# One decoder layer on eight cores: input tiles loaded ahead, output stores per block, and the memory projection moved into the first pass's attention

## The chip, the cores and the metric

One Trainium2 chip, eight cores, each running the same program on its own share of the batch: one prompt sequence of 2,048 tokens and 16 sample sequences of 8 tokens. The metric is the device time in microseconds (us) of the slowest core; less is better.

## The reference

A hybrid decoder layer on prompt and sample rows with the same weights, model width 1,024, feed-forward width 2,816, 4 attention heads over 256 memory tokens:

```python
def layer_forward(x, conv_buf, lru_h, pool_buf, mem_k, mem_v, pos0, p):
    x = x + 0.5 * swiglu(rmsnorm(x, p['ffn1_norm']), ...)
    h = rmsnorm(x, p['mix_norm'])
    proj = h @ p['w_in']
    u_lru, gate, u_pool = jnp.split(proj, [LRU_WIDTH, 2 * LRU_WIDTH], axis=-1)
    u_conv, conv_buf = causal_conv(u_lru, conv_buf, p['conv_w'], p['conv_b'])
    hs, lru_h = rglru(u_conv, lru_h, ...)
    y_lru = jax.nn.gelu(gate) * hs
    y_pool, pool_buf = pool_mixer(u_pool, pool_buf, pos0, p['pool_w'], p['pool_scale'])
    x = x + jnp.concatenate([y_lru, y_pool], axis=-1) @ p['w_out']
    x = x + cross_attend(rmsnorm(x, p['xattn_norm']), mem_k, mem_v, p['xattn_wq'], p['xattn_wo'])
    x = x + 0.5 * swiglu(rmsnorm(x, p['ffn2_norm']), ...)
    return x, conv_buf, lru_h, pool_buf
```

For the prompt, `mem_k` and `mem_v` are `rmsnorm(mem) @ wk` and `rmsnorm(mem) @ wv`, and both are outputs too. The layer's result goes through a last RMSNorm and is the main output.

## The kernel before

Each core keeps the rows transposed: `xT` holds the 1,024 features on partitions and chunks, and up to 1,152 tokens as columns. The tokens go in two passes (L801): pass 0 takes prompt tokens 0 to 1,023 as two sub-blocks of 512 columns, pass 1 the other 1,024 prompt tokens and a third sub-block of the 128 sample rows. Each pass runs in this order: load the tiles, norm 0, feed-forward 1, the mixer (sub-block by sub-block), the attention, norm 4, feed-forward 2, norm 5 in place, store the tiles.

- **Loading** (L810 to L826): tiles of 128 tokens x 1,024 floats (512 KB) come by DMA from SyncE's queue (SP) into one of two buffers `stg`. TensorE (PE) transposes the two halves of a tile, four 128x128 blocks each, into PSUM, and ScalarE (ACT) copies each half into `xT` (L824).
- **Storing** (L845 to L862): the same the other way. TensorE transposes two halves of a tile (L855), ScalarE copies both into a `stg` buffer (L858), SP stores it (L861). Loads and stores share the two `stg` buffers.
- **`norm`** (L356): 8 squares on ScalarE (L361), 8 matmuls with a constant for the mean over features (L366), the square root on ScalarE (L370), a reciprocal on VectorE (DVE, L372) and 8 multiplications there (L379, or L375 where `xT` is overwritten).
- **The memory projection** (L390 to L456) is at the program's start, ahead of all tiles: load the 256 memory rows (1,024 KB, L396), transpose them (L406), norm them (L417 to L425), and multiply by `wk` and `wv`, 192 matmuls of 256 columns through `mmgroup` (L252). Keys and values stay in `kT` and `Vb` and are also stored from `kst` and `vst`.
- **Weights** come through a ring of six buffers (`ringload`, L234): GpSimd (POOL) issues each slab in program order as soon as its buffer has been read.
- **`regA`** is one scratch region of 19,456 words per partition, used in turn by the memory projection, the feed-forward (its first 12,672 words), the mixer and the attention. Between users stands `ra_barrier` (L231), a small VectorE memset that waits for all readers of the key "RA".

Nothing reorders the work. `Prog.add` (L40) records each operation with the keys it reads and writes, `build` (L78) derives the semaphore waits, and each engine runs its operations in the order in which they were added. In `norm`, the `Sqrt` of one sub-block is added ahead of the next sub-block's squares, so this is their order on ScalarE:

```python
for (sbi, c0, Wd) in sbs:
    norm(5, c0, Wd, xk(sbi), hk(sbi), inplace=True)
for (dst, col, sbi) in otiles:
```

Of the kernel before, what the change touches and what calls it, by code (L numbers as in the profile page):

```python
# [10 lines left out]
ALU = mybir.AluOpType  # L11
# [130 lines left out]
def build_nc():  # L142
# [27 lines left out]
    with contextlib.ExitStack() as es:  # L170
# [60 lines left out]
        def ra_barrier():  # L231
            P.add("dve", lambda e: e.memset(bar[:, 0:1], 0.0), writes=["RA", "bar"])
# [153 lines left out]
        def hk(sbi):  # L386
# [8 lines left out]
        P.stage(2)  # L395
        P.add("sp", lambda e: e.dma_start(out=mstage, in_=mem.rearrange("(a p) c -> p a c", p=128)),  # L396
              reads=["RA"], writes=["mstage"], dma="mstage")
        for mc in range(2):
            for half in range(2):
                b = bank("mm")  # L400

                def emit(e, mc=mc, half=half, b=b):
                    last = None
                    for cc in range(4):
                        c = half * 4 + cc
                        last = e.transpose(psb[b][:, cc * 128:(cc + 1) * 128], mstage[:, mc, c * 128:(c + 1) * 128], ident_f[:])  # L406
                    return last
                P.add("pe", emit, reads=["mstage", "ident_f", "RA"], writes=[PS(b)])
                P.add("act", lambda e, mc=mc, half=half, b=b: e.copy(
                    memT[:, half * 4:half * 4 + 4, mc * 128:(mc + 1) * 128],  # L410
                    psb[b][:, :].rearrange("p (c m) -> p c m", c=4)),
                    reads=[PS(b), "RA"], writes=[("memTc", half * 4 + cc) for cc in range(4)])
        mkeys_in = [("memTc", c) for c in range(8)]
        mTk = [("mT", c) for c in range(8)]
        def mem_norm():
            for c in range(8):
                P.add("act", lambda e, c=c: e.activation(mT[:, c, :], memT[:, c, :], AF.Square),  # L417
                      reads=[mkeys_in[c], "RA"], writes=[mTk[c]])
            b = 6
            mmgroup(psb[b][:, 0:256], [(onesm_b[:], mT[:, c, :]) for c in range(8)], reads=mTk + ["onesm_b", "RA"], bnk=b)  # L420
            P.add("act", lambda e: e.activation(rstd[0][:, 0:256], psb[b][:, 0:256], AF.Sqrt, bias=epsc[:, 0:1]),
                  reads=[PS(b), "epsc"], writes=[("rstd", 0)])
            P.add("dve", lambda e: e.reciprocal(rstd[0][:, 0:256], rstd[0][:, 0:256]), reads=[("rstd", 0)], writes=[("rstd", 0)])
            for c in range(8):
                P.add("dve", lambda e, c=c: e.scalar_tensor_tensor(mT[:, c, :], memT[:, c, :], gains[:, 3, c:c + 1],  # L425
# [496 lines left out]
```

How the kernel before makes its waits and increments, by code:

```python
                def body(eng):  # L102
# [8 lines left out]
                                key, val = ("d", p.dma), p.dma_cnt  # L111
                            else:
                                key, val = ("e", p.eng), p.idx
                            if val > need.get(key, 0):
                                need[key] = val
                        for key, val in need.items():
                            if waited.get(key, 0) >= val:
                                continue
                            waited[key] = val
                            sem = dsem[key[1]] if key[0] == "d" else esem[key[1]]
                            eng.wait_ge(sem, val)
                        ins = op.emit(eng)
                        if op.dma is not None:
                            if isinstance(ins, (list, tuple)):
                                assert len(ins) == op.n_dma
                                for x in ins:
                                    x.then_inc(dsem[op.dma], 16)
                            else:
                                assert op.n_dma == 1
                                ins.then_inc(dsem[op.dma], 16)
                        elif op.sig:
                            ins.then_inc(esem[ename], 1)
```

## Time and profile before

| what | value |
|---|---|
| median of 2 runs | 1983.15 us (1982.3 to 1983.99) |
| the profiled execution | 1982.57 us |
| its span on the slowest core (first to last instruction) | 1980.7 us |
| spans of the eight cores | 1974.6 to 1980.7 us |
| TensorE busy | 1545.9 us, 78% of the span |
| VectorE, ScalarE, GpSimd busy | 34%, 26%, 11% |
| granted TensorE clock, mean of core 0 | 0.872 of full speed |

The profile is one execution on the slowest core. Time stands in microseconds from the span's start. "PE" is TensorE's matmul, "SPq" and "POOLq" are DMA issues of SyncE and GpSimd. The chain that ended last is followed back from the last instruction: each piece is the operation, transfer or issue time for which the next one waited. In a timeline row the first number is the start, the second the length, and "x8" the number of instructions merged. Lengths of TensorE are modelled, so its starts are read rather than its busy time. The 1.9 us between span and time of the execution lie around the span.

### The profile page before, as it was taken

What the parts mean: (1) busy time and instruction counts of PE and PEld (TensorE: products, weight loads), DVE (VectorE), ACT (ScalarE), POOL (GpSimd) and SP (SyncE); (2) the same over time, 40 slices, a digit from 0 to 9 for tenths busy, and PEclk for the clock granted to TensorE, in tenths of its full rate; (3) what the DMA queues carried; (4) which work ended last, traced back from release to release, by engine and by line L of the source; (5) the groups of instructions that cost most, each with busy time, mean ns of one, the idle gap of its engine ahead of it and who ended that gap; (6) DMA issues with size and microseconds to landing.
All of it is one profiled execution on the core that took longest, in us unless ns stands there. A gap on an engine that the chain in (4) does not pass through costs nothing.

```text
span 1980.7 us, 23808 instructions; the slowest of 8 cores (1974.6 to 1980.7 us)
## 1 busy us (share of the span) xinstructions
PE 1545.9 (78%) x8564; PEld 771.7 (39%) x8564; DVE 673.7 (34%) x1088; ACT 515.7 (26%) x942; POOL 221.7 (11%) x281
## 2 busy tenths in 40 slices
PE   4479999645578899985699998654577557999995
PEld 4334444212233344444355554221342443455553
DVE  2042211555645412122422212556547104322114
ACT  2231110345231211013311100516343332111104
POOL 4001110101000011100011110100100220011100
PEclk8679999867798999997799999777778559999998
DMA  9916595545332457945055773535840997355912
GB/s 125 196 22 82 68 103 68 68 50 64 43 43 32 54 68 82 99 60 171 14 74 73 76 78 50 64 44 64 109 70 1 155 164 86 43 65 69 98 16 96
DMA packets 276663, 148.87 MB, mean 75 GB/s; under 512 B 96819, under 2 KB 262707, under 8 KB 276534
## 3 DMA queue, kind: packets, MB, share of 16 engines
q0 software_dynamic: 269616, 125.06, 53.4%
q1 hardware_dynamic: 6934, 22.30, 3.5%
q8 instruction: 71, 1.16, 0.2%
q14 instruction: 42, 0.34, 0.1%
HBM read 260.94 MB, written 11.67 MB: 138 GB/s over the span
## 4 chain that ended last, share of the span: by engine, by line
PE 65%; DVE 16%; DMA 8%; ACT 6%; issue 5%; DVEq 0%; SPq 0%; ACTq 0%; POOL 0%; POOLq 0%
PE psb L252 63%; DVE hT L379 4%; DMA regA<-ck 3%; DVE rstd L372 3%; DVE regA L712 3%; DMA stg<-xp 2%; DVE regA L577 2%; ACT hT L361 1%; DVE regA L627 1%; PE psb L821 1%; DMA yp<-stg 1%; DVE regA L553 1%; PE psb L739 1%; DMA ring<-wo 1%; DVE regA L584 1%
## 5 line engine op out<-in xcount | busy, mean ns | idle before, releaser
L252 PE MATMUL psb<-hT,ring 128*128 128x512 bf16 (+1 forms) x4960 | 959.8, 357 | 151.2 <-DVE hT L642 64.2
L252 PEld LDWEIGHTS psb<-hT,ring 128*128 128x128 bf16 x4960 | 455.3, 100 | 656.6 <-issue 216.1
L252 PE MATMUL psb<-regA,ring 128*128 128x512 bf16 (+2 forms) x1824 | 332.6, 345 | 0.0
L480 DVE TENSOR_TENSOR regA<-sgt,psb 128x512 bf16<-128x512 f32 (+1 forms) x220 | 133.1, 607 | 492.6 <-PE psb L252 484.0
L478 ACT ACTIVATE sgt<-psb 128x512 f32<-128x512 f32 (+1 forms) x220 | 117.3, 533 | 526.8 <-PE psb L252 503.6
L252 PEld LDWEIGHTS psb<-regA,ring 128*128 128x128 bf16 x1824 | 164.3, 98 | 167.2
L361 ACT ACTIVATE hT<-xT 128x512 bf16<-128x512 f32 (+1 forms) x200 | 96.7, 555 | 356.9 <-DVE xT L490 290.0
L490 DVE SCALAR_TENSOR_TENSOR xT<-psb,xT 128x512 f32<-128x512 f32 (+1 forms) x80 | 48.9, 611 | 274.4 <-PE psb L252 274.4
L372 DVE RECIPROCAL rstd<-rstd 128x512 f32<-128x512 f32 (+1 forms) x25 | 71.7, 2868 | 130.2 <-ACT rstd L370 130.2
L252 PE MATMUL psb<-hT,onesm_b 128*128 128x512 bf16 (+1 forms) x200 | 57.6, 447 | 66.9 <-ACT hT L361 66.9
L379 DVE SCALAR_TENSOR_TENSOR hT<-xT,gains_s,rstd 128x512 bf16<-128x512 f32 (+1 forms) x160 | 95.1, 665 | 3.0 <-DVE rstd L372 2.0
L712 DVE RECIPROCAL regA<-psb 128x512 f32<-128x512 f32 x16 | 53.6, 3349 | 58.8 <-PE psb L252 58.6
L821 PE MATMUL psb<-ident_f,stg 128*128 128x128 f32 x136 | 31.3, 413 | 47.7 <-DMA stg<-xp 45.3
L238 POOL DMA_DIRECT2D ring<-f1g x22 | 19.3, 877 | 381.1 <-PE psb L252 304.8
L252 PEld LDWEIGHTS psb<-hT,onesm_b 128*128 128x128 bf16 x200 | 20.6, 115 | 101.2 <-issue 92.7
L238 POOL DMA_DIRECT2D ring<-win x30 | 26.3, 876 | 269.1 <-PE psb L252 269.1
L238 POOL DMA_DIRECT2D ring<-f2g x22 | 19.3, 878 | 324.0 <-PE psb L252 305.4
L553 DVE SCALAR_TENSOR_TENSOR regA<-regA,convw_s 128x512 f32<-128x512 f32 (+1 forms) x60 | 36.2, 668 | 44.1 <-ACT regA L548 44.0
L370 ACT ACTIVATE rstd<-psb,epsc 128x512 f32<-128x512 f32 (+1 forms) x25 | 15.6, 623 | 126.9 <-PE psb L252 126.8
L821 PEld LDWEIGHTS psb<-ident_f,stg 128*128 128x128 f32 x136 | 26.1, 218 | 52.6 <-issue 52.4
L743 ACT COPY regA<-psb 128x1024 bf16<-128x1024 bf16 x32 | 30.8, 1015 | 50.3 <-PE psb L739 50.3
L667 DVE TENSOR_TENSOR xT<-xT,psb 128x512 f32<-128x512 f32 (+1 forms) x40 | 24.3, 608 | 52.8 <-PE psb L252 52.8
(149 smaller groups left out, 932.6 us busy)
## 6 DMA issues: line engine op xcount, KB each, us to landing
ring<-win POOLq DMA_DIRECT2D x30, 512.0 KB, 7.1
ring<-f1g POOLq DMA_DIRECT2D x22, 512.0 KB, 7.9
ring<-f1u POOLq DMA_DIRECT2D x22, 512.0 KB, 9.1
ring<-f1d POOLq DMA_DIRECT2D x16, 704.0 KB, 12.4
ring<-f2g POOLq DMA_DIRECT2D x22, 512.0 KB, 7.6
ring<-f2u POOLq DMA_DIRECT2D x22, 512.0 KB, 7.8
ring<-f2d POOLq DMA_DIRECT2D x16, 704.0 KB, 11.3
ring<-wout POOLq DMA_DIRECT2D x20, 512.0 KB, 7.9
```

The costliest lines, as they stand in the source:

```text
L238: P.add("pool", lambda e, dst=dst, src=src: e.dma_start(out=dst, in_=src), writes=[("ring", s)], dma=f"ring{s}")
L252: last = e.matmul(out_ap, l, r, start=(i == 0), stop=(i == n - 1))
L361: P.add("act", lambda e, c=c: e.activation(dst[:, c, c0:c0 + Wd] if not inplace else hT[:, c, c0:c0 + Wd], src[:, c, c0:c0 + Wd], AF.Squar ...
L372: P.add("dve", lambda e: e.reciprocal(rstd[r][:, 0:Wd], rstd[r][:, 0:Wd]), reads=[("rstd", r)], writes=[("rstd", r)])
L379: P.add("dve", lambda e, c=c: e.scalar_tensor_tensor(dst[:, c, c0:c0 + Wd], src[:, c, c0:c0 + Wd], gains[:, gi, c:c + 1], rstd[r][:, 0:Wd] ...
L478: P.add("act", lambda e, t=t, bg=bg, Wd=Wd: e.activation(sgt[t][:, 0:Wd], psb[bg][:, 0:Wd], AF.Silu), reads=[PS(bg)], writes=[("sgt", t)])
L480: P.add("dve", lambda e, t=t, bu=bu, Wd=Wd, f=f, c0=c0: e.tensor_tensor(a_bf[:, f, c0:c0 + Wd], sgt[t][:, 0:Wd], psb[bu][:, 0:Wd], ALU.mul ...
L490: P.add("dve", lambda e, bo=bo, d=d, c0=c0, Wd=Wd: e.scalar_tensor_tensor(xT[:, d, c0:c0 + Wd], psb[bo][:, 0:Wd], 0.5, xT[:, d, c0:c0 + Wd ...
L553: P.add("dve", lambda e, c=c, k=k: e.scalar_tensor_tensor(f3(CV, c), uLv(c)[:, :, k:k + L], convw[:, c, k:k + 1], f3(CV, c), ALU.mult, ALU ...
L577: P.add("dve", lambda e, dstb=dstb, cur=cur, lo=lo, sh=sh, TT=TT: e.tensor_tensor(dstb[:, :, lo:TT], cur[:, :, lo:TT], cur[:, :, lo - sh:T ...
L712: P.add("dve", lambda e, rd=rd, bd=bd: e.reciprocal(rd, psb[bd][:, 0:512]), reads=[PS(bd), "RA"], writes=[("rd", pi)])
L821: last = e.transpose(psb[b][:, cc * 128:(cc + 1) * 128], stg[k][:, c * 128:(c + 1) * 128], ident_f[:])
```

## The change

- The tiles no longer use `stg`. `regA` from word 12,672 on is divided into six slots of 1,024 words (`rb_slot`), outside what the feed-forward uses, with a barrier key "RB" of its own (`rb_barrier`; all other users of "RA" also read "RB", and only the feed-forward's barrier leaves it out). Slots 0 to 3 take input tiles (`load_dma`), slots 4 and 5 output tiles (`out_tile`).
- `consume_tile` and `out_tile` copy the first half of a tile on ScalarE and the second on VectorE.
- At the program's start the prompt tiles of pass 0 are loaded first, four ahead, and norm 0 of a sub-block follows directly on its four tiles.
- The memory projection becomes `mem_phase` and is called in the attention of pass 0, behind the barrier and ahead of norm 2. Its own code is as before, with other offsets in `regA`.
- After the attention of pass 0 the first four tiles of pass 1 are loaded. Behind feed-forward 2 the work goes sub-block by sub-block: norm 5, its output tiles, then (pass 0 only) the next pass's input tiles and norm 0 of the same sub-block. The sample tile and its norm come last.

```diff
+        self.rb_with_ra = True
...
+        if self.rb_with_ra and "RA" in reads and "RB" not in reads:
+            reads = list(reads) + ["RB"]
...
-        def ra_barrier():
-            P.add("dve", lambda e: e.memset(bar[:, 0:1], 0.0), writes=["RA", "bar"])
+        def ra_barrier(rb=True):
+            P.rb_with_ra = rb
+            P.add("dve", lambda e: e.memset(bar[:, 0:1], 0.0), writes=["RA", "bar"] + (["RB"] if rb else []))
+
+        def rb_barrier():
+            P.add("dve", lambda e: e.memset(bar[:, 1:2], 0.0), writes=["RB", "bar1"])
+
+        def rb_slot(k):
+            return ra_f32(12672 + 1024 * k, 1024)
...
-        memT = ra_f32(0, 2048).rearrange("p (c m) -> p c m", c=8)
-        mT = ra_bf16(2048, 2048).rearrange("p (c m) -> p c m", c=8)
-        kst = ra_f32(3072, 2048).rearrange("p (a c) -> p a c", a=2)
-        vst = ra_f32(5120, 2048).rearrange("p (a c) -> p a c", a=2)
-        mstage = ra_f32(7168, 2048).rearrange("p (a c) -> p a c", a=2)
...
+        def mem_phase():
+            memT = ra_f32(7168, 2048).rearrange("p (c m) -> p c m", c=8)
+            mT = ra_bf16(9216, 2048).rearrange("p (c m) -> p c m", c=8)
+            kst = ra_f32(10240, 2048).rearrange("p (a c) -> p a c", a=2)
+            vst = ra_f32(12288, 2048).rearrange("p (a c) -> p a c", a=2)
+            mstage = ra_f32(14336, 2048).rearrange("p (a c) -> p a c", a=2)
+            P.add("sp", lambda e: e.dma_start(out=mstage, in_=mem.rearrange("(a p) c -> p a c", p=128)),
+                  reads=["RA"], writes=["mstage"], dma="mstage")
...
-            ra_barrier()
+            ra_barrier(rb=False)
...
-        def xattn(sbs, with_sample):
+        def xattn(sbs, with_sample, with_mem=False):
             ra_barrier()
+            if with_mem:
+                mem_phase()
...
+        def load_dma(src):
+            k = cnt["in"] % 4
+            cnt["in"] += 1
+            P.add("sp", lambda e, k=k, src=src: e.dma_start(out=rb_slot(k), in_=src), reads=["RB"], writes=[("rbs", k)], dma=f"rbs{k}")
+            return k
+
+        def consume_tile(k, col, sbi):
+            for half in range(2):
+                b = bank("mm")
+
+                def emit(e, k=k, half=half, b=b):
+                    last = None
+                    for cc in range(4):
+                        c = half * 4 + cc
+                        last = e.transpose(psb[b][:, cc * 128:(cc + 1) * 128], rb_slot(k)[:, c * 128:(c + 1) * 128], ident_f[:])
+                    return last
+                P.add("pe", emit, reads=[("rbs", k), "ident_f", "RB"], writes=[PS(b)])
+                eng = "act" if half == 0 else "dve"
+                fn = (lambda e, half=half, b=b, col=col: e.copy(
+                    xT[:, half * 4:half * 4 + 4, col:col + 128], psb[b][:, :].rearrange("p (c m) -> p c m", c=4))) if half == 0 else \
+                     (lambda e, half=half, b=b, col=col: e.tensor_copy(
+                    xT[:, half * 4:half * 4 + 4, col:col + 128], psb[b][:, :].rearrange("p (c m) -> p c m", c=4)))
+                P.add(eng, fn, reads=[PS(b)], writes=[("x", half * 4 + cc, sbi) for cc in range(4)])
+
+        def out_tile(dst, col, sbi):
+            k = 4 + cnt["outs"] % 2
+            cnt["outs"] += 1
+            for half in range(2):
+                b = bank("mm")
+
+                def emit(e, half=half, b=b, col=col):
+                    last = None
+                    for cc in range(4):
+                        c = half * 4 + cc
+                        last = e.transpose(psb[b][:, cc * 128:(cc + 1) * 128], xT[:, c, col:col + 128], ident_f[:])
+                    return last
+                P.add("pe", emit, reads=[("x", half * 4 + cc, sbi) for cc in range(4)] + ["ident_f"], writes=[PS(b)])
+                if half == 0:
+                    P.add("act", lambda e, b=b, k=k: e.copy(rb_slot(k)[:, 0:512], psb[b][:, :]),
+                          reads=[PS(b), "RB"], writes=[("rbs", k)])
+                else:
+                    P.add("dve", lambda e, b=b, k=k: e.tensor_copy(rb_slot(k)[:, 512:1024], psb[b][:, :]),
+                          reads=[PS(b), "RB"], writes=[("rbs", k)])
+            ok = ("o", cnt["odma"]); cnt["odma"] += 1; out_keys.append(ok)
+            P.add("sp", lambda e, k=k, dst=dst: e.dma_start(out=dst, in_=rb_slot(k)),
+                  reads=[("rbs", k), "RB"], writes=[ok], dma=f"rbs{k}")
+
...
+        P.stage(3)
+        tiles, _ = pass_tiles(0)
+        pend = [load_dma(t[0]) for t in tiles[:4]]
+        nxt = 4
+        for i, (src, col, sbi) in enumerate(tiles):
+            consume_tile(pend.pop(0), col, sbi)
+            if nxt < len(tiles):
+                pend.append(load_dma(tiles[nxt][0]))
+                nxt += 1
+            if i % 4 == 3:
+                P.stage(4)
+                sb_ = SBS[0][sbi]
+                norm(0, sb_[1], sb_[2], xk(sbi), hk(sbi))
+                P.stage(3)
+
...
+            xattn(sbs, pass_idx == 1, with_mem=(pass_idx == 0))
+            ntiles = []
+            pend = []
+            nxt = 0
+            if pass_idx == 0:
+                P.stage(9)
+                rb_barrier()
+                ntiles, _ = pass_tiles(1)
+                pend = [load_dma(t[0]) for t in ntiles[:4]]
+                nxt = 4
+            else:
+                rb_barrier()
...
-            P.stage(8 + 6 * pass_idx)
             for (sbi, c0, Wd) in sbs:
+                P.stage(8 + 6 * pass_idx)
                 norm(5, c0, Wd, xk(sbi), hk(sbi), inplace=True)
...
+                for (dst, col, s2) in otiles:
+                    if s2 == sbi:
+                        out_tile(dst, col, sbi)
+                if pass_idx == 0:
+                    P.stage(9)
+                    for (src, col, s2) in ntiles:
+                        if s2 == sbi:
+                            consume_tile(pend.pop(0), col, sbi)
+                            if nxt < len(ntiles):
+                                pend.append(load_dma(ntiles[nxt][0]))
+                                nxt += 1
+                    P.stage(10)
+                    norm(0, c0, Wd, xk(sbi), hk(sbi))
+            if pass_idx == 0:
+                P.stage(9)
+                for (src, col, s2) in ntiles:
+                    if s2 == 2:
+                        consume_tile(pend.pop(0), col, 2)
+                P.stage(10)
+                norm(0, 1024, 128, xk(2), hk(2))
```

In the rows below, the lines of the changed kernel stand some 10 lines later: its L262 is L252 before, L371 is L361, L380 is L370; L827 transposes an input tile and L831 is ScalarE's copy of it, L847 transposes an output tile and L851 is ScalarE's copy of it.

TensorE, from the program's start to feed-forward 1, before (the last rows of the memory projection, the tiles, the two norm means, feed-forward 1):

```order
L252 MATMUL psb<-regA,ring 128x256 x16
L252 MATMUL psb<-ring,regA 128x256 x64
L821 MATMUL psb<-ident_f,stg 128x128 x64
L252 MATMUL psb<-hT,onesm_b 128x512 x16
L252 MATMUL psb<-hT,ring 128x512 x704
```

and of the change:

```order
L325 MATMUL psb<-ident_f,stg 128x112 x4
L827 MATMUL psb<-ident_f,regA 128x128 x32
L262 MATMUL psb<-hT,onesm_b 128x512 x8
L827 MATMUL psb<-ident_f,regA 128x128 x32
L262 MATMUL psb<-hT,onesm_b 128x512 x8
L262 MATMUL psb<-hT,ring 128x512 x704
```

The memory projection is gone from this place, and the norm mean of the first sub-block stands between its four tiles and the next four.

ScalarE, from the last mixer of pass 0 into its attention, before:

```order
L609 ACTIVATE regA<-regA,hvec 128x512 x4
L612 ACTIVATE regA<-regA 128x512 x4
L619 ACTIVATE regA<-regA,onec 128x512 x4
L361 ACTIVATE hT<-xT 128x512 x8
L370 ACTIVATE rstd<-psb,epsc 128x512
```

and of the change:

```order
L629 ACTIVATE regA<-regA,onec 128x512 x4
L419 COPY regA<-psb 128x4x128 x4
L427 ACTIVATE regA<-regA 128x256 x8
L431 ACTIVATE rstd<-psb,epsc 128x256
L445 COPY regA<-psb 128x256 x8
L459 COPY regA<-psb 128x256 x8
L371 ACTIVATE hT<-xT 128x512 x8
L380 ACTIVATE rstd<-psb,epsc 128x512
```

The memory projection's 29 operations stand between the mixer's last square root (L619 before) and the first squares of the attention's norm.

ScalarE, the end of pass 1, before (norm 5 of the second and third sub-block, then the copies of all nine output tiles):

```order
L361 ACTIVATE hT<-xT 128x512 x8
L370 ACTIVATE rstd<-psb,epsc 128x512
L361 ACTIVATE hT<-xT 128x128 x8
L370 ACTIVATE rstd<-psb,epsc 128x128
L858 COPY stg<-psb 128x512 x18
```

and of the change:

```order
L371 ACTIVATE hT<-xT 128x512 x8
L380 ACTIVATE rstd<-psb,epsc 128x512
L851 COPY regA<-psb 128x512 x4
L371 ACTIVATE hT<-xT 128x512 x8
L380 ACTIVATE rstd<-psb,epsc 128x512
L851 COPY regA<-psb 128x512 x4
L371 ACTIVATE hT<-xT 128x128 x8
L380 ACTIVATE rstd<-psb,epsc 128x128
L851 COPY regA<-psb 128x512
```

The copies of a sub-block's output tiles now stand ahead of the next sub-block's squares.

## Rows read from the trace of the kernel before

**Rows 1.** The page, the chain that ended last: share of the span by engine.

```profile
PE 65%; DVE 16%; DMA 8%; ACT 6%; issue 5%; DVEq 0%; SPq 0%; ACTq 0%; POOL 0%; POOLq 0%
```

**Rows 2.** Chain that ended last, program start: start us, us, what (releaser, buffer<-source, line).

```profile
7.68 9.43 DMA regA<-mem
...
26.30 1.28 ACT L421
...
33.53 23.43 PE psb L252 x192
58.03 13.94 DMA stg<-xp
72.21 1.96 PE psb L821 x8
74.24 9.02 DMA stg<-xp
...
85.52 4.48 DMA stg<-xp
...
101.42 4.27 ACT hT L361 x8
105.83 3.59 PE psb L252 x8
110.28 3.36 DVE rstd L372
...
119.27 231.94 PE psb L252 x1064
```

**Rows 3.** DMA issues from 0 to 120 us: operation, count, KB each, median us to landing.

```profile
ring<-f1u POOLq DMA_DIRECT2D x3, 512.0 KB, 26.0
```

**Rows 4.** Timeline, attention of the first pass: start us, us, engine, line, operation.

```profile
521.56 1.89 PE L252 MATMUL psb<-hT,onesm_b 128*128 128x512 bf16 x8
...
522.47 0.06 DVE L232 MEMSET bar<- 128x1 f32 x1
```

**Rows 5.** Timeline, between the passes.

```profile
891.59 5.39 DVE L375 SCALAR_TENSOR_TENSOR xT<-xT,gains_s,rstd 128x512 f32<-128x512 f32 x8
...
965.69 9.02 PE L252 MATMUL psb<-hT,ring 128*128 128x512 bf16 x40
...
976.88 13.35 PE L252 MATMUL psb<-hT,ring 128*128 128x512 bf16 x77 [2.18 <-DVE regA L480]
```

**Rows 6.** Groups by line, 880 to 977 us: busy us, mean ns, idle before, releasers.

```profile
L821 PE MATMUL psb<-ident_f,stg 128*128 128x128 f32 x72 | 16.4, 404 | 18.6 <-DMA stg<-xp 17.1 <-DMA stg<-xsm 1.5
```

**Rows 7.** Timeline, the program's end.

```profile
1943.26 0.69 DVE L490 SCALAR_TENSOR_TENSOR xT<-psb,xT 128x512 f32<-128x512 f32 x1 [4.06 <-PE psb L252]
...
1951.73 5.39 DVE L375 SCALAR_TENSOR_TENSOR xT<-xT,gains_s,rstd 128x512 f32<-128x512 f32 x8
...
1977.57 0.33 SPq L861 DMA_DIRECT2D ys<-stg  x1
```

**Rows 8.** Chain that ended last, the program's end.

```profile
1948.07 4.26 ACT hT L361 x8
...
1958.55 0.61 PE psb L252 x8
...
1961.08 2.68 DMA yp<-stg
```

**Rows 9.** Groups by line, shapes apart, whole span: busy us, mean ns, idle before.

```profile
L858 ACT COPY stg<-psb 128x512 f32<-128x512 f32 x34 | 19.6, 586 | 15.5 <-DMA yp<-stg 11.0 <-PE psb L855 2.5
...
L370 ACT ACTIVATE rstd<-psb,epsc 128x512 f32<-128x512 f32 x20 | 13.7, 687 | 109.1 <-PE psb L252 109.1
...
L361 ACT ACTIVATE hT<-xT 128x128 bf16<-128x128 f32 x40 | 8.5, 296 | 0.0
...
L372 DVE RECIPROCAL rstd<-rstd 128x128 f32<-128x128 f32 x5 | 4.7, 946 | 0.2 <-ACT rstd L370 0.2
...
L375 DVE SCALAR_TENSOR_TENSOR xT<-xT,gains_s,rstd 128x128 f32<-128x128 f32 x8 | 2.2, 345 | 0.1
```

More of the change, by code:

```diff
@@ L398, in build_nc @@
[L398 to L425, printed above, removed]
-                                                                   rstd[0][:, 0:256], ALU.mult, ALU.mult),
-                      reads=[mkeys_in[c], ("rstd", 0), "gains", mTk[c], "RA"], writes=[mTk[c]])
@@ L428, in build_nc @@
-        mem_norm()
-        for j in range(4):
-            Ks, kkey = wslab("wk", j)
-            for mc in range(2):
-                b = bank("mm")
-                mmgroup(psb[b][:, 0:256], [(mT[:, kc, mc * 128:(mc + 1) * 128], Ks[:, kc, :]) for kc in range(8)],
-                        reads=mTk + [kkey, "RA"], bnk=b)
-                P.add("act", lambda e, b=b, mc=mc, j=j: e.copy(kst[:, mc, j * 256:(j + 1) * 256], psb[b][:, 0:256]),
-                      reads=[PS(b), "RA"], writes=[("kst", mc, j)])
-            for dc in range(2):
-                b = bank("mm")
-                mmgroup(psb[b][:, 0:256], [(Ks[:, kc, dc * 128:(dc + 1) * 128], mT[:, kc, :]) for kc in range(8)],
-                        reads=mTk + [kkey, "RA"], bnk=b)
-                P.add("dve", lambda e, b=b, dc=dc, j=j: e.tensor_copy(kT[:, 2 * j + dc, :], psb[b][:, 0:256]),
-                      reads=[PS(b)], writes=[("kT", 2 * j + dc)])
@@ L443, in build_nc @@
-        for j in range(4):
-            Vs, vkey = wslab("wv", j)
-            for mc in range(2):
-                b = bank("mm")
-                mmgroup(psb[b][:, 0:256], [(mT[:, kc, mc * 128:(mc + 1) * 128], Vs[:, kc, :]) for kc in range(8)],
-                        reads=mTk + [vkey, "RA"], bnk=b)
-                P.add("act", lambda e, b=b, mc=mc, j=j: e.copy(vst[:, mc, j * 256:(j + 1) * 256], psb[b][:, 0:256]),
-                      reads=[PS(b), "RA"], writes=[("vst", mc, j)])
-                P.add("dve", lambda e, b=b, mc=mc, j=j: e.tensor_copy(Vb[:, mc, j * 256:(j + 1) * 256], psb[b][:, 0:256]),
-                      reads=[PS(b)], writes=[("Vb", mc, j)])
@@ new lines, in out_tile @@
+        def out_tile(dst, col, sbi):
+            k = 4 + cnt["outs"] % 2
+            cnt["outs"] += 1
+            for half in range(2):
+                b = bank("mm")
+                def emit(e, half=half, b=b, col=col):
+                    last = None
+                    for cc in range(4):
+                        c = half * 4 + cc
+                        last = e.transpose(psb[b][:, cc * 128:(cc + 1) * 128], xT[:, c, col:col + 128], ident_f[:])
+                    return last
+                P.add("pe", emit, reads=[("x", half * 4 + cc, sbi) for cc in range(4)] + ["ident_f"], writes=[PS(b)])
[5 more added lines that the diff above has]
+                          reads=[PS(b), "RB"], writes=[("rbs", k)])
+            ok = ("o", cnt["odma"]); cnt["odma"] += 1; out_keys.append(ok)
+            P.add("sp", lambda e, k=k, dst=dst: e.dma_start(out=dst, in_=rb_slot(k)),
+                  reads=[("rbs", k), "RB"], writes=[ok], dma=f"rbs{k}")
@@ new lines, in build_nc, with pass_tiles @@
+        cnt["in"] = 0
+        cnt["outs"] = 0
+        def pass_tiles(pi):
+            t = [(xp[(pi * 8 + i) * 128:(pi * 8 + i + 1) * 128, :], i * 128, i // 4) for i in range(8)]
+            o = [(yp[(pi * 8 + i) * 128:(pi * 8 + i + 1) * 128, :], i * 128, i // 4) for i in range(8)]
+            if pi == 1:
+                t.append((xsm, 1024, 2))
+                o.append((ys, 1024, 2))
+            return t, o
+        SBS = {0: [(0, 0, 512), (1, 512, 512)], 1: [(0, 0, 512), (1, 512, 512), (2, 1024, 128)]}
@@ L827, in build_nc @@
+        for pass_idx in range(2):
+            sbs = SBS[pass_idx]
+            tiles, otiles = pass_tiles(pass_idx)
             P.stage(4 + 6 * pass_idx)
-            for (sbi, c0, Wd) in sbs:
-                norm(0, c0, Wd, xk(sbi), hk(sbi))
             ffn("f1", sbs)
```

99 lines of the change are left out of this document (50 added, 49 removed).

## The prediction

> **What bounds the kernel now.** I read the page's chain first: the reader is to see that 65% of it is TensorE, 16% VectorE and only 8% transfers [rows 1]. So most of the span is matmuls that this change doesn't touch, and what it can move lies in four places where TensorE stands still: the start, the attention of pass 0, the seam between the passes, the end. I then followed the chain through the start [rows 2], looked at how long a weight slab is on its way there [rows 3], and read the timelines and waits of the other three places [rows 4 to 8].
>
> At the start, feed-forward 1 begins at 119.27: 57 us go to the memory projection, then the tiles come in pairs, the first 13.94 us after its issue, the next 9.02, then 4.48, and the two norms follow [rows 2]. The first pairs are slow because slabs are on the way too: one of feed-forward 1 takes 26.0 us to land then [rows 3].
>
> ScalarE's order decides more than it shows at first. At the end, the second sub-block's `xT` was complete at 1943.95 (1943.26 + 0.69), yet its squares began at 1948.07: they stood behind the first sub-block's square root, which waited for TensorE [rows 7, 8]. An operation that is ready does not pass one that waits.
>
> A norm, taken as a chain, is 8 squares 4.27, means 3.59, square root 0.69, reciprocal 3.36, 8 multiplications 5.39 [rows 2, 5, 9]. The means take 1.89 instead of 3.59 where TensorE comes straight from other matmuls [rows 4]. That is the spread I give them.
>
> **The change, place by place.**
>
> *Start.* The tiles take the memory load's place in SP's queue, at 7.68. That load, 1,024 KB, landed 9.43 us later, at 17.11 [rows 2]: two tiles. The next two I give the undisturbed pair's 4.48 [rows 2]: 21.6. The ring's first slabs are issued by GpSimd at about the time of the first landing, as before, so the last four tiles come among slabs: two pairs of 9.02 make 18.0 [rows 2], and the last lands at 39.6. Then its transposes (1.96) and the copy on VectorE (taken as the 0.69 of another VectorE operation that reads 512 columns of PSUM [rows 7]) with gaps to 42.7, squares to 47.0, means to 50.7 [rows 2]. Feed-forward 1 begins at 50.8 instead of 119.27: **-68.5**. The tail of that norm runs beside the first matmuls in both kernels. Bounds: with pairs of 4.48 the tiles are early, but TensorE then has the first sub-block's means before the next transposes; counting these at half their length I come to 45.5 (-73.8). With pairs of 13.94 the last lands at 49.5 and feed-forward 1 begins at 60.7 (-58.6).
>
> *Attention of pass 0.* The memory projection comes back here, behind the barrier at 522.5 [rows 4], and nothing runs beside it: the norm that follows stands behind it on TensorE and ScalarE. Load 9.43, to 532.0; from landing to the first of the 192 matmuls it was 33.53 - 17.11 = 16.4, less a table load of 1.28 which should not recur, since ScalarE's last operation before it is again a square root: to 547.1; matmuls 23.43, to 570.5 [rows 2]. Before, the first sub-block's squares were done while ScalarE had nothing else to do during the mixer; now they follow ScalarE's last copy: 0.6 for copy and gaps, squares 4.27, means 3.7, to 579.1. These means ended at 523.45 (521.56 + 1.89) before [rows 4]. **+55.6**. From there on it goes as before. The slabs of `wk` and `wv` I cost at nothing: they are issued as the mixer's slabs are read, some 10 us ahead of the barrier, and have another 25 us until they are used; without that cover it is a rival below. The stores of keys and values (2 MB) lie beside the attention. Bounds: a load of 4.48 gives +50.7; one of 13.94 with the table load gives +61.4.
>
> The Trainium skill (DMA: Bandwidth & Descriptors, section Bandwidth) times a 1 MB load at 6.15 us, with the other core of the pair idle. The row for the same size is 9.43 with all eight cores at work [rows 2], and I keep the row. By the page's figure the load in the attention would be 3.3 us shorter and the sum, by this estimate, 1987.5.
>
> *Between the passes.* Up to the end of the first sub-block's multiplications, 896.98 (891.59 + 5.39), nothing changes [rows 5]. Then, in the new order of ScalarE and TensorE:
> - four output tiles through two slots: the first is copied by 898.9 (transposes of the second half 1.0, copy 0.69, gaps). Two slots turn over in one store, 2.68 [rows 8], plus both copies in series (the second waits for the first: 0.59 [rows 9] and 0.69) and gaps, 4.2; the third is copied at 903.1, the fourth at 905.1;
> - four input tiles, long loaded: 4.5 more, to 909.6, at the pace of the copies;
> - norm 0 of the sub-block: squares to 913.9, means 917.6, root 918.4;
> - only now the second sub-block's squares for norm 5: 922.6, means 926.4, root 927.1. VectorE is at norm 0 until 927.2; reciprocal and multiplications to 936.1;
> - its eight tiles, again 12.6 us: 948.7; norm 0: squares 953.0, means 956.8, root 957.5, VectorE to 966.5;
> - VectorE's half of the sample tile stands behind these: 967.3; its last squares and means (0.61 [rows 8]): feed-forward 1 begins at 968.9.
>
> Before, it began at 965.69 and then stood still from 974.71 (965.69 + 9.02) to 976.88 for VectorE, as good as a start at 967.9 [rows 5]. **+1.0**: the loads' waits are gone, and as much new waiting of one engine on another has come. Bounds: four means at 1.89 make -5.8; tiles at the pace of cold transposes, 1.96 each [rows 2], make about +6.
>
> *End.* The multiplications of the first sub-block end at 1957.12 (1951.73 + 5.39) as before [rows 7]. ScalarE's copy of the fourth tile ends 7.4 later, 1964.5; only then come the second sub-block's squares, to 1968.8, means 1972.5, root 1973.3, VectorE 1982.2; its tiles on ScalarE to 1989.6. The third sub-block: squares 1.7, means and gaps 0.7, root with gaps 0.6, reciprocal 0.95, multiplications 2.2 [rows 8, 9], transposes and copy 1.7, and the last store issued at 1997.7. Before it was 1977.57 [rows 7]. **+20.1**. Bounds: two means at 1.89 and quicker tiles, +15; a colder TensorE, +22.
>
> Sum: -68.5 + 55.6 + 1.0 + 20.1 = +8.2. On the profiled execution's 1982.57 this makes 1990.8, so 1991. The median of the runs is 0.6 above that execution; I make no correction.
>
> **Rivals.**
>
> *It does what its name says.* If stores and loads are hidden and the norms cost no more than before, the start and the attention give -12.9, the seam loses the 18.6 us in which TensorE waited for tiles [rows 6], and both passes together the 11.0 us in which ScalarE waited for stores [rows 9]: 1982.6 - 42.5 = 1940. For it speaks that these waits stand in the rows; against it ScalarE's order at the end, and that a ready operation was seen to wait there [rows 7, 8].
>
> *Everything short.* TensorE keeps its quick pace through the tiles and means, and the loads are undisturbed: start -73.8, attention +50.7, seam -5.8, end +15: -13.9, so 1969. Against it: means right after a wait took 3.59 [rows 2].
>
> *The memory projection starves in its new place, slower than before.* Its load queues behind slabs like the pair of 13.94, and the fifth and later slabs, which can only be issued when the first `wk` slabs have been read (about 552), take 26.0 us as at the start [rows 3]: the third `wv` slab lands at 578, where TensorE wants it at 566. 4.5 + 12 on top of the sum: 2007. It decides from the point where such a slab takes longer than some 14 us. For it: 12 slabs and 3 MB of other traffic in some 60 us. Against it: at the start the same slabs were in company as well, and the 192 matmuls ran through in 23.43 [rows 2].
>
> **How the numbers follow.** The forecast with its own bounds (1980 to 2000) gets 0.55, "everything short" and what lies between it and the forecast 0.15, the starved projection 0.2, the name's promise 0.06, things not priced 0.04. The range 1972 to 2008 leaves out the 0.06 and some of the rest. Two per cent is about what a measurement of this kernel can tell from no change: faster by more means under 1943.5, slower by more over 2022.8. Faster: 0.06, almost all of it the name's promise. Slower: 0.05, the starved projection together with a late start. Within: 0.89.
>
> **What would show it.** In the changed kernel's timeline, right: feed-forward 1 begins between 46 and 56; the means of the attention's first norm in pass 0 end some 12 us earlier on the span's clock than before (523.5 - 68.5 + 55.6 = 510.6); the seam, from the last matmul of feed-forward 2 to feed-forward 1, is as long as before; the last store is issued some 50 us after the last large matmul instead of some 31; at the end the squares of the second sub-block begin right behind the fourth tile's copy. Wrong: a wait of TensorE for a slab inside the 192 matmuls; a seam shorter by over 10 us; squares at the end that run ahead of copies; or large matmuls of the two feed-forwards that take another time than before, which no term here allows for.

## The result, and the profile after

The changed kernel takes 1995.36 us against 1982.56 for the kernel before, run beside it: a ratio of 1.0063 [1.0053, 1.0074], about 12.5 us slower. The forecast was 1991, 8 slower, so the sign and the range hold; the terms behind it hold less evenly. Some executions of every kernel run some per cent longer, with a lower granted clock on the cores of one die; only the others are compared here.

Page, after: the line of the span, and the chain that ended last by engine.

```profile
span 1993.8 us, 23807 instructions; the slowest of 8 cores (1985.5 to 1993.8 us)
PE 67%; DVE 16%; ACT 6%; DMA 5%; issue 5%; DVEq 0%; SPq 0%; ACTq 0%; POOL 0%; POOLq 0%
```

Against [rows 1] the transfers' share has fallen from 8% to 5%: the change does take transfers off the path. TensorE's share has risen from 65% to 67%. To see where the time went, the span is cut at the table loads for the square root that follow each feed-forward, and at the one ahead of feed-forward 2; these are found in the chain of each core. Medians of six cores (0, 1, 3, 5, 6, 7), in us, except for the last line, which is that of the slowest core of each kernel ("none": no change was forecast):

| stretch | before | after | change | forecast |
|---|---|---|---|---|
| start to end of feed-forward 1, pass 0 | 350.7 | 287.9 | -62.8 | -68.5 |
| mixer and attention, pass 0 | 292.2 | 345.0 | +52.8 | +55.6 |
| feed-forward 2, pass 0 | 243.0 | 243.0 | 0.0 | none |
| seam and feed-forward 1, pass 1 | 341.3 | 341.3 | 0.0 | +1.0 |
| mixer and attention, pass 1 | 439.4 | 441.8 | +2.3 | none |
| feed-forward 2, pass 1 | 275.1 | 274.8 | -0.4 | none |
| last square root's table load to the end | 34.5 | 54.9 | +20.3 | +20.1 |

They add up to +12.2. Over all eight cores the first two changes are -63.4 and +54.4, the others the same within 0.4. In the changed kernel three of the six cores (0, 6, 7) are ahead of the other three by some 2 us at the first cut and 5 at the second, so a term here is good to 2 or 3 us.

**The start.** Chain that ended last, after, core 5 (start us, us, what):

```profile
8.41 10.24 DMA regA<-xp
18.79 4.51 PE psb L827 x20
...
64.39 224.50 PE psb L262 x1032
```

This is the second tile: it lands 10.24 us after its issue, and no later tile stands in the chain. The issues up to feed-forward 1 (0 to 60 us), after:

```profile
regA<-xp SPq DMA_DIRECT2D x8, 512.0 KB, 10.6
ring<-f1u POOLq DMA_DIRECT2D x3, 512.0 KB, 22.7
```

Tiles and slabs travel together here, and half of the tiles need 10.6 us or less. The last tile is issued at 23.9 and none takes more than 12.6 us, so all have landed by 36.5. The wait is elsewhere. Timeline of the start, after:

```profile
7.82 16.87 SPq L816 DMA_DIRECT2D regA<-xp  x8
...
14.93 1.94 PE L827 MATMUL psb<-ident_f,regA 128*128 128x128 f32 x8 [2.16 <-DMA regA<-xp]
...
34.20 3.35 DVE L382 RECIPROCAL rstd<-rstd 128x512 f32<-128x512 f32 x1 [9.15 <-ACT rstd L380]
...
37.66 5.39 DVE L389 SCALAR_TENSOR_TENSOR hT<-xT,gains_s,rstd 128x512 bf16<-128x512 f32 x8
42.97 0.68 DVE L833 COPY xT<-psb 128x512 f32<-128x512 f32 x1
43.80 2.79 PE L827 MATMUL psb<-ident_f,regA 128*128 128x128 f32 x12 [8.45 <-DVE xT L833]
...
54.16 7.07 PE L262 MATMUL psb<-hT,ring 128*128 128x512 bf16 x32
...
64.39 1.28 DVE L490 TENSOR_TENSOR regA<-sgt,psb 128x512 bf16<-128x512 f32 x2 [0.26 <-DVE bar L236]
64.39 15.78 PE L262 MATMUL psb<-hT,ring 128*128 128x512 bf16 x65 [3.15 <-DVE bar L236]
```

VectorE copies one half of every tile in this kernel. Its copies for the second sub-block (42.97 and on) stand in program order behind the whole of the first sub-block's norm 0: the reciprocal and eight multiplications, 34.20 to 43.05. TensorE needs their PSUM banks back and waits 8.45 us. Feed-forward 1 begins at 54.16; at 64.39 it goes on after a stop of 3.15 us, when VectorE, through with the second norm, comes to its barrier (L236) and its first product.

**The attention of pass 0.** Timeline, after, core 5:

```profile
462.67 0.39 SPq L406 DMA_DIRECT2D regA<-mem  x1
...
471.91 3.65 PE L416 MATMUL psb<-ident_f,regA 128*128 128x128 f32 x16 [10.14 <-DMA regA<-mem]
...
514.70 3.53 PE L262 MATMUL psb<-hT,onesm_b 128*128 128x512 bf16 x8 [4.77 <-ACT hT L371]
```

and the matmuls of the projection in the chain:

```profile
462.67 9.00 DMA regA<-mem
...
486.87 23.08 PE psb L262 x192
```

The projection stands alone: load, transposes, norm, 192 matmuls without a break, and only then the norm whose means answer to those of [rows 4].

**The seam.** Timeline, after, core 5:

```profile
876.49 0.69 DVE L500 SCALAR_TENSOR_TENSOR xT<-psb,xT 128x512 f32<-128x512 f32 x1 [4.05 <-PE psb L262]
...
878.19 1.28 ACT L380 ACT_TABLE_LOAD   x1 [5.03 <-PE psb L262]
...
883.74 5.39 DVE L385 SCALAR_TENSOR_TENSOR xT<-xT,gains_s,rstd 128x512 f32<-128x512 f32 x8
...
900.33 4.26 ACT L371 ACTIVATE hT<-xT 128x512 bf16<-128x512 f32 x8
...
908.40 0.69 ACT L380 ACTIVATE rstd<-psb,epsc 128x512 f32<-128x512 f32 x1 [3.81 <-PE psb L262]
908.99 4.25 ACT L371 ACTIVATE hT<-xT 128x512 bf16<-128x512 f32 x8
...
958.40 7.95 PE L262 MATMUL psb<-hT,ring 128*128 128x512 bf16 x28
```

The squares at 908.99 are the second sub-block's for norm 5. Their input has been complete since feed-forward 2 ended (876.49 + 0.69), some 30 us earlier; they stand behind the first sub-block's norm 0 of the next pass. The tiles themselves no longer wait for their loads, as a row of the groups by line from 868 to 966 us shows, which answers to [rows 6]:

```profile
L827 PE MATMUL psb<-ident_f,regA 128*128 128x128 f32 x72 | 10.4, 292 | 2.3 <-ACT regA L851 1.2 <-DVE regA L854 0.7 <-issue 0.2
```

18.6 us of waiting in front of these transposes have become 2.3, and yet the stretch is as long as before.

**The end.** Timeline, after, core 5:

```profile
1944.48 5.39 DVE L385 SCALAR_TENSOR_TENSOR xT<-xT,gains_s,rstd 128x512 f32<-128x512 f32 x8
...
1956.46 0.59 ACT L851 COPY regA<-psb 128x512 f32<-128x512 f32 x1 [1.09 <-DMA yp<-regA]
1956.94 4.26 ACT L371 ACTIVATE hT<-xT 128x512 bf16<-128x512 f32 x8
...
1969.26 5.39 DVE L385 SCALAR_TENSOR_TENSOR xT<-xT,gains_s,rstd 128x512 f32<-128x512 f32 x8
...
1981.70 1.70 ACT L371 ACTIVATE hT<-xT 128x128 bf16<-128x128 f32 x8
...
1990.47 0.33 SPq L857 DMA_DIRECT2D ys<-regA  x1
```

Here the three norms run one after another: each sub-block's squares begin when the last copy of the sub-block ahead of it ends (1956.94 behind 1956.46, 1981.70 behind the next four copies). In [rows 7] the last store was issued 25.8 us after the first sub-block's multiplications began; now it is 46.0.

### The profile page after: what moved, and what is told of

It reads as the page before. It is cut to its first block, busy times and chain, and to the rows that moved or that the text cites. A ratio compares the mean times of both kernels' runs of the same rounds, so it can differ in the third digit from the quotient of the medians.

```text
span 1993.8 us, 23807 instructions; the slowest of 8 cores (1985.5 to 1993.8 us)
## 1 busy us (share of the span) xinstructions
PE 1550.7 (78%) x8564; PEld 775.2 (39%) x8564; DVE 698.1 (35%) x1124; ACT 496.8 (25%) x908; POOL 221.2 (11%) x281
## 4 chain that ended last, share of the span: by engine, by line
PE 67%; DVE 16%; ACT 6%; DMA 5%; issue 5%; DVEq 0%; SPq 0%; ACTq 0%; POOL 0%; POOLq 0%
PE psb L262 64%; DVE hT L389 4%; DVE rstd L382 3%; DMA regA<-ck 3%; DVE regA L724 2%; ACT hT L371 2%; DVE regA L587 2%; DVE xT L385 1%; DVE regA L637 1%; DVE regA L563 1%; PE psb L751 1%; PE psb L847 1%; DMA ring<-wo 1%; DVE regA L594 1%; DMA yp<-regA 1%
## 5 line engine op out<-in xcount | busy, mean ns | idle before, releaser
L262 PE MATMUL psb<-hT,ring 128*128 128x512 bf16 (+1 forms) x4960 | 957.2, 357 | 152.5 <-DVE hT L652 63.3
L262 PEld LDWEIGHTS psb<-hT,ring 128*128 128x128 bf16 x4960 | 454.8, 100 | 654.9 <-issue 212.5
L262 PE MATMUL psb<-regA,ring 128*128 128x512 bf16 (+2 forms) x1824 | 332.2, 345 | 0.0
L262 PEld LDWEIGHTS psb<-regA,ring 128*128 128x128 bf16 x1824 | 164.0, 98 | 167.1
L371 ACT ACTIVATE hT<-xT 128x512 bf16<-128x512 f32 (+1 forms) x200 | 96.9, 554 | 364.9 <-DVE xT L500 290.0
L262 PE MATMUL psb<-hT,onesm_b 128*128 128x512 bf16 (+1 forms) x200 | 60.1, 464 | 76.2 <-ACT hT L371 76.2
L262 PEld LDWEIGHTS psb<-hT,onesm_b 128*128 128x128 bf16 x200 | 21.5, 120 | 109.4 <-issue 101.9
L847 PE MATMUL psb<-ident_f,xT 128*128 128x128 f32 x136 | 28.3, 391 | 40.8 <-DVE xT L385 40.8
L751 PE MATMUL psb<-ident_b,regA 128*128 128x128 bf16 x256 | 29.5, 307 | 18.1 <-DMA regA<-ck 18.1
L847 PEld LDWEIGHTS psb<-ident_f,xT 128*128 128x128 f32 x136 | 25.3, 210 | 45.5 <-issue 45.5
## 6 DMA issues: line engine op xcount, KB each, us to landing
ring<-f1u POOLq DMA_DIRECT2D x22, 512.0 KB, 10.5
```

The lines of the kernel that those rows point to most:

```text
L262: last = e.matmul(out_ap, l, r, start=(i == 0), stop=(i == n - 1))
L371: P.add("act", lambda e, c=c: e.activation(dst[:, c, c0:c0 + Wd] if not inplace else hT[:, c, c0:c0 + Wd], src[:, c, c0:c0 + Wd], AF.Squar ...
L751: last = e.transpose(pb[:, col:col + 128], Kst[sl][:, mc, h * 256 + dc * 128:h * 256 + (dc + 1) * 128], ident_b[:])
L847: last = e.transpose(psb[b][:, cc * 128:(cc + 1) * 128], xT[:, c, col:col + 128], ident_f[:])
```

## The experiments

The theory after the result: the change is two gains and two losses. Loads ahead and the freed start gain; the memory projection in the attention gives nearly all of that back, and the order by blocks costs 20 us at the end and eats the gain at the seam, because a norm's squares wait behind the copies, and at the seam also the next norm, of the block ahead. The rivals: that the new output slots or VectorE's copies lengthen the end, that the order at the seam is harmless and the loads' waits were hidden anyway, and that slabs, not VectorE, held up the start. All ratios are to the kernel before, run beside the experiment; the changed kernel stands at 1.0063, and what a run gains on the changed kernel is the difference of two such ratios. Two of the kernels have too few times for an interval (the end's order alone one, the projection back at the start two); there the times themselves are compared.

**The end in its old order.** All three norms, then all nine tiles:

```diff
+            if pass_idx == 1:
+                for (sbi, c0, Wd) in sbs:
+                    norm(5, c0, Wd, xk(sbi), hk(sbi), inplace=True)
+                for (dst, col, s2) in otiles:
+                    out_tile(dst, col, s2)
+                continue
             for (sbi, c0, Wd) in sbs:
```

> The changed kernel, with the end of pass 1 alone put back into its old order (norm 5 of all three sub-blocks, then the nine output tiles); slots, and the copies split between ScalarE and VectorE, stay. Theory, the order of each engine sets the end: the second sub-block's squares start right behind the first square root, but VectorE's half copies now stand behind its multiplications for all three sub-blocks, so the first store is issued some 24 us after the last large matmul and two tiles follow per 4.2 us: 11 us less than the changed kernel, about 1984. Rival, the new stores (two slots, two copies in series) make the end long: the end stays within 3 us of the changed kernel's, about 1995.

One run of 1984.46 us, about 11 less than the changed kernel. The end took 43.9 us (1982.6 - 1938.70, core 6) instead of 54.9: with the order undone, half of the loss is back. What stays should be VectorE's half copies, which in this order stand behind the multiplications of all three sub-blocks: the first begins at 1961.47. The next kernel takes that away as well:

```diff
-                if half == 0:
-                    P.add("act", lambda e, b=b, k=k: e.copy(rb_slot(k)[:, 0:512], ...
+                if True:
+                    P.add("act", lambda e, b=b, k=k, half=half: e.copy(
+                        rb_slot(k)[:, half * 512:(half + 1) * 512], ...
```

> As the run with the old order at the end, and all copies of output tiles on ScalarE, as before the change. Theory of the order: now nothing of the copies waits for VectorE, the end is as long as before the change (34.5 us from the table load of the last norm to the end, where the changed kernel has 54.9), and the time some 20 us below the changed kernel's, about 1975. Rival, the slots: no more than 5 us gained over the changed kernel.

0.9963 [0.9946, 0.998], about 20 us faster than the changed kernel. The end took 35.65 us (1972.6 - 1936.95, core 3), near the 34.5 of the kernel before. In its timeline the second norm's squares start beside the first norm's reciprocal:

```profile
1938.83 4.25 ACT L371 ACTIVATE hT<-xT 128x512 bf16<-128x512 f32 x8
1939.04 3.35 DVE L382 RECIPROCAL rstd<-rstd 128x512 f32<-128x512 f32 x1 [3.49 <-ACT rstd L380]
...
1969.35 0.33 SPq L857 DMA_DIRECT2D ys<-regA  x1
```

**The same from the other side.** The kernel before, with nothing of the change but the order by blocks at the end; its buffers and its copies, all on ScalarE, stay:

```diff
-            for (sbi, c0, Wd) in sbs:
-                norm(5, c0, Wd, xk(sbi), hk(sbi), inplace=True)
-            for (dst, col, sbi) in otiles:
+            for blocks in ([(0,), (1,), (2,)] if pass_idx == 1 else [(0, 1)]):
+                for (sbi, c0, Wd) in sbs:
+                    if sbi in blocks:
+                        norm(5, c0, Wd, xk(sbi), hk(sbi), inplace=True)
+                for (dst, col, sbi) in otiles:
+                    if sbi not in blocks:
+                        continue
...
```

> The kernel before, with one part of the change alone: at the end of pass 1 norm 5 and the output tiles go sub-block by sub-block; the two stg buffers and ScalarE's copies stay as they were. Theory, the order alone makes the end longer: 19 to 21 us more than before, about 2003. Rival, the slots and split copies made it longer: within 4 us of before.

1.0099 [1.0084, 1.0115], 19.7 us. Its end is 55.6 us long (2003.6 - 1947.96). Timeline:

```profile
1965.34 1.31 ACT L862 COPY stg<-psb 128x512 f32<-128x512 f32 x2 [0.33 <-DMA yp<-stg]
1966.55 4.26 ACT L361 ACTIVATE hT<-xT 128x512 bf16<-128x512 f32 x8
...
2000.50 0.33 SPq L865 DMA_DIRECT2D ys<-stg  x1
```

The order alone, without the change's slots and without VectorE's copies, costs the whole 20 us. In this order the slots and the copies are no cause of their own at the end; VectorE's copies matter only once the order is put right, as the pair above shows.

**The seam in its old order.** Both norms 5, then all output tiles, all input tiles, all norms 0; the loads ahead stay:

```diff
+            if pass_idx == 0:
+                for (sbi, c0, Wd) in sbs:
+                    norm(5, c0, Wd, xk(sbi), hk(sbi), inplace=True)
+                for (dst, col, s2) in otiles:
+                    out_tile(dst, col, s2)
+                for (src, col, s2) in ntiles:
+                    consume_tile(pend.pop(0), col, s2)
+                    ...
+                for (sbi, c0, Wd) in SBS[1]:
+                    norm(0, c0, Wd, xk(sbi), hk(sbi))
+                continue
```

> The changed kernel, with the seam between the passes alone put back into the old order (norm 5 of both sub-blocks, eight output tiles, nine input tiles, norm 0 of all three), the tiles still loaded ahead. Theory, the seam stayed as long as it was because norms that used to overlap now run one after another: VectorE's first product of feed-forward 1 comes some 13 us earlier than in the changed kernel, about 1982. Rival, the seam is bound by the copies and a slow TensorE whatever the order: within 4 us of the changed kernel, about 1993 to 1997.

1.001 [0.9999, 1.002], about 10.5 us faster than the changed kernel. The seam with its feed-forward takes 332.6 us instead of 341.3. Timeline:

```profile
876.39 1.28 ACT L380 ACT_TABLE_LOAD   x1 [5.04 <-PE psb L262]
...
890.70 5.39 DVE L385 SCALAR_TENSOR_TENSOR xT<-xT,gains_s,rstd 128x512 f32<-128x512 f32 x8
896.01 1.28 DVE L854 COPY regA<-psb 128x512 f32<-128x512 f32 x2
896.77 16.53 SPq L857 DMA_DIRECT2D yp<-regA  x8
...
948.29 9.74 PE L262 MATMUL psb<-hT,ring 128*128 128x512 bf16 x40
```

Feed-forward 1 begins 71.9 us after the table load of norm 5 (948.29 - 876.39); in the changed kernel it is 80.2 (958.40 - 878.19). So the loads ahead, with the slots and split copies that came with them, are worth some 9 us at the seam, and the order by blocks gives just that back. It isn't all there is: the first store is issued at 896.77, since VectorE's half of the first tile stands behind both norms 5.

**The start's copies on ScalarE alone.**

```diff
-                eng = "act" if half == 0 else "dve"
+                eng = "act" if half == 0 or only_act else "dve"
...
-            consume_tile(pend.pop(0), col, sbi)
+            consume_tile(pend.pop(0), col, sbi, only_act=True)
```

> The changed kernel, with the copies of input tiles at the program's start all on ScalarE; VectorE takes no half there. Theory, the second four tiles were not late at the start, their copies on VectorE waited in its queue behind norm 0 of the first sub-block (34.2 to 43.1 in the changed kernel's trace): feed-forward 1 starts at about 49 instead of 54.2, 5 us less, about 1990. Rival, the transfers of the second four tiles set the start: feed-forward 1 starts at 54 again, no less time.

1.0027 [1.0016, 1.0037], about 7 us faster than the changed kernel. Timeline:

```profile
35.80 4.00 ACT L831 COPY xT<-psb 128x512 f32<-128x512 f32 x8
...
36.52 2.09 PE L827 MATMUL psb<-ident_f,regA 128*128 128x128 f32 x16 [0.37 <-ACT xT L831]
...
47.45 7.63 PE L262 MATMUL psb<-hT,ring 128*128 128x512 bf16 x32
```

With the same loads, TensorE goes through the last tiles' transposes by 38.61 without waiting for any of them, and feed-forward 1 begins at 47.45 instead of 54.16; it ends 6.6 us earlier (281.3 against 287.9, medians). So the tiles were there, and VectorE's order was what held the start up. The transfers of the second four tiles are ruled out as its cause; the stop of TensorE behind the second norm stays, 2.64 us here.

**The memory projection back at the start**, behind its load, with four tile loads issued right behind that load:

```diff
-        pend = [load_dma(t[0]) for t in tiles[:4]]
+        pend = []
+        mem_phase(lambda: pend.extend([load_dma(t[0]) for t in tiles[:4]]))
...
-                  with_mem=(pass_idx == 0))
+                  with_mem=False)
```

> The changed kernel, with the memory projection alone back at the program's start, behind four tile loads that are now issued ahead. Theory, the projection costs its full 55 us in the attention because nothing runs beside it there, and the tile loads hide behind it at the start: the attention gets 55 us shorter, the start some 36 us longer (the second four tiles are still loaded among slabs), 19 us less in all, about 1976. Rival, the move pays for itself because the start saves what the attention loses: 1995 or more.

Two times, 1983.02 and 1983.94 us, about 12 less than the changed kernel, 7 more than expected. The attention's stretch is 289.0 us (-56 against the changed kernel), but feed-forward 1 ends at 326.4 (+38.5). By these medians some 17 us are gained; the time is that of the slowest core, and the cores of this run lie 15 us apart (spans of 1966.1 to 1981.2). A slab came late:

```profile
59.67 3.57 PE L262 MATMUL psb<-ring,regA 128*128 128x256 bf16 x16 [4.45 <-DMA ring<-wv]
```

This is a wait of the kind that the third rival foresaw, at the start rather than in the attention: 4.45 us for a `wv` slab, with tiles and slabs on the way together. Moving the projection into the attention is a poor trade by this, +56 for -38.5; without an interval the size stays rough. What would be won if the projection were hidden is the next question.

**The projection in pieces inside feed-forward 1.** The function becomes a generator that yields between its steps, and the feed-forward runs one step per pair of slabs; the memory rows come into the two `stg` buffers, and one staging buffer serves keys and values in turn:

```diff
-        def mem_phase():
+        def mem_pieces():
...
+                yield
...
-        def ffn(pfx, sbs):
+        def ffn(pfx, sbs, between=None):
...
+                next(between, None)
             for d in range(8):
...
-            ffn("f1", sbs)
+            ffn("f1", sbs, mem_pieces() if pass_idx == 0 else None)
```

> The changed kernel, with the memory projection taken out of the attention and spread in pieces over the eleven slab pairs of feed-forward 1 in pass 0 (memory rows loaded into the two idle stg buffers, keys and values stored from one shared buffer). Theory, of its 55 us only the matmuls are work of TensorE and the rest is a chain with nothing beside it: the attention gets 53 to 55 us shorter, feed-forward 1 some 23 to 28 us longer (192 matmuls of 107 ns, 8 means, 16 transposes, some stalls behind the square root and the reciprocal), 25 to 32 us less in all, about 1967. Rival, the projection's work itself is the price wherever it stands (slabs, PSUM traffic): less than 10 us gained.

0.9884 [0.9871, 0.9898], about 35.5 us faster than the changed kernel and 23 faster than the kernel before. Feed-forward 1 ends at 311.5 (+23.6), the attention's stretch is 288.9 (-56). What is paid is about what its 192 matmuls alone take in the changed kernel, 23.08: by this sum the load, the copies and the norm cost next to nothing beside the feed-forward's matmuls. The Trainium skill (Perfetto Trace Analysis, section Optimization Strategy) says that interleaving regimes may help where the most-contended engine changes over time; this pair of runs agrees, with 32 us by these stretches.

**All of it together.** The projection inside feed-forward 1, the start's copies on ScalarE, seam and end in the old order of norms, the first sub-block's output tiles copied by ScalarE alone, and six output slots at the end:

```diff
-            k = 4 + cnt["outs"] % 2
+            k = slots[cnt["outs"] % len(slots)]
...
-                if half == 0:
+                if half == 0 or sbi == 0:
```

> The changed kernel with what the runs point to together: memory projection in feed-forward 1, both seam and end in the old order of norms, output tiles of the first sub-block copied by ScalarE alone, six output slots at the end, start copies on ScalarE. If the parts add up: 25 to 32 us from the projection, 10 to 18 at the seam, 20 to 27 at the end, 5 at the start, so 60 to 80 us below the changed kernel, 1915 to 1935, over 2% faster than before. If they trade with each other (the time of one place returns as a wait in the next): above 1955.

0.9647 [0.9634, 0.9661], 1916.23 us: 3.5% faster than the kernel before and some 82 us faster than the changed one. Its end:

```profile
1882.74 1.28 ACT L380 ACT_TABLE_LOAD   x1 [6.26 <-PE psb L262]
...
1884.62 4.25 ACT L371 ACTIVATE hT<-xT 128x512 bf16<-128x512 f32 x8
...
1911.61 0.33 SPq L865 DMA_DIRECT2D ys<-regA  x1
```

By stretches against the changed kernel: feed-forward 1 ends at 304.7 (+16.8), the attention's stretch is 288.8 (-56), the seam's 325.2 (-16), the end 32.2 (-22.7). That makes -78, and the spans of the two slowest cores lie 78.9 apart (1993.8 and 1914.9). The 82 comes from ratios, and the kernel before itself took 1985.8 beside this run against 1982.3 beside the changed kernel. The loads ahead and the region that the change added are kept; what differs is the order around them, and where the projection stands.

## Why the prediction was right or wrong

**The start: the step that failed.** Forecast -68.5, measured -62.8. The forecast put the last tile's landing at 39.6, among slabs, and gave VectorE's copy of it 0.69 us "with gaps". Both are wrong, in opposite directions. The tiles were there by the time TensorE reached them (all had landed by 36.5, and the run with ScalarE's copies transposes the last of them by 38.61 without waiting for a load); in the changed kernel VectorE got to its copies of the second sub-block only at 42.97, behind a norm. The text had named the rule itself, that an operation which is ready does not pass one that waits, and applied it to ScalarE at the end and to VectorE's sample tile at the seam, but not to VectorE here. Feed-forward 1 then began at 54.16, not 50.8. A smaller part of the miss: "the tail of that norm runs beside the first matmuls in both kernels" holds for the kernel before, but in the changed one TensorE stood still for 3.15 us until VectorE's products began at 64.39. From there on the rest of the difference is within what the cores differ by.

**The attention of pass 0.** Forecast +55.6, measured +52.8 for the whole stretch. From the barrier to the end of the first means it is 55.6 us on core 5 (462.67 to 518.23), where it was 0.98 before, so +54.6 there; the other five cores have +53.7 to +54.6. Up to there the mis-sized term is the load, taken as 9.43: on the six cores it took 7.2 to 9.2. All steps behind the load came out: 15.2 us from landing to the first of the 192 matmuls (15.1 forecast), 23.08 for these (23.43), a square root without a table load. The larger part of the difference lies behind these means, where the forecast had "from there on it goes as before": up to the table load ahead of feed-forward 2 the six cores take 116.9 to 118.4 us; before, five took 119.6 and core 5 took 116.6. TensorE's granted clock goes with it: in the first 47 us of that stretch it is 0.89 on all six cores and on core 5 before, and 0.85 on the other five before. Why it was higher wasn't tried. So the sign named for this place, means ending some 12 us earlier than before, came in part: on the six cores they end 5 to 11 us earlier.

**The seam.** Forecast +1.0, measured 0.0. Counted from the end of the first sub-block's multiplications, the squares of norm 0 end after 15.5 us (forecast 16.9), the squares of the second sub-block's norm 5 after 24.1 (25.6), and feed-forward 1 begins after 69.3 (71.9). The mechanism, loads' waits replaced by waits of one engine's order on another's, is shown by the run in the old order, 10.5 us faster.

**The end.** Forecast +20.1, measured +20.3, and step by step: the fourth tile's copy 7.2 us after the multiplications (forecast 7.4), the second norm's means 15.05 (15.4), its multiplications 24.8 (25.1), the last store 40.6 (40.6). The run that puts this order alone into the kernel before costs 19.7.

**Not in the forecast.** The mixer and attention of pass 1 took 2.3 us more. The chain there goes through the cache loads (`ck`) in both kernels, about 10 us each; why it is longer wasn't tried and stays open. The total missed by some 4 us because the misses offset each other: +5.7 at the start, -2.8 in the attention, -1.0 at the seam, +0.2 at the end, and +2.3 and -0.4 in pass 1, where nothing was forecast. That so little is left is partly luck.

**The rivals.** "It does what its name says" (1940) falls: its condition was that the norms cost no more than before, and the two kernels with the end's order changed show that they do. "Everything short" (1969) falls with the start. The starved projection (2007) didn't come about in the attention, where the 192 matmuls ran in 23.08 without waiting for a slab; a wait of that kind, 4.45 us, came up only in the run with the projection back at the start.

## What to carry to other kernels

On engines that run their queue in order, ask of every operation that a change moves ahead what stands behind it on that engine: handling one block to its end before the next makes three norms that ran under each other run in a row, here 20 us. Look at every engine in the same way: a copy shared out to a second engine is quick only where that engine's queue is free of waiting work. And a phase that is moved to where nothing runs beside it costs its full length; cut up and put between independent large matmuls it costs about its own TensorE time, here 24 us instead of 56.

## What the runs showed of the hardware that was not expected

Tile loads of 512 KB that left while weight slabs were on the way landed with a median of 10.6 us, and the `f1u` slabs beside them in 22.7, where the kernel before had 26.0 for the same slabs beside its own tiles [rows 3]. In the combined kernel the mean granted TensorE clock of the cores was 0.885 to 0.890, in the changed kernel 0.872 to 0.876; how much of its gain goes with this wasn't tried.
